# Opening of a hybrid decoder step: gains from one row, weight pieces in another order, normalisation of the second block on another engine

## The edit

Both gains come as one row of 2 x 1024 values; TensorE spreads it over 128 partitions by matmuls with a column of ones, VectorE copies out the norm gain and ScalarE the final gain. The convolution weights, pool scales and the samples' convolution state come as one array. The zb piece is split in two, and the weight transfers are issued earlier in GpSimd's program. The first four tiles are normalised, transposed and evacuated in halves, with the evacuations of the first half on ScalarE and of the second on VectorE, placed behind the squares and normalisations of later tiles. Fifteen matmuls on zeros, in groups of four, three, two, four and two, stand between TensorE's opening operations. The samples' v projections come after all four of block 0. Tiles 4 to 7 are normalised on VectorE and transposed between the output projections of block 0, and their x loads wait for later weight pieces.

```diff
-W_PIECES = [[(COL_V + 128 * g, 128)] for g in GS_DOWN] + [[(COL_ZB, 512)]] + [
+W_PIECES = [[(COL_V + 128 * g, 128)] for g in GS_DOWN] + [[(COL_ZB + 256, 256)], [(COL_ZB, 256)]] + [
...
-    sc_d = din("sc", [128, 4, 2 * NS]).ap()
-    ng_d = din("ng", [128, D]).ap()
+    gains_d = din("gains", [1, 2 * D]).ap()
-    cw_d = din("cw", [128, 12]).ap()
+    const_d = din("consts", [128, 16 + 8 * NS]).ap()
-    psc_d = din("psc", [128, 4]).ap()
-    fg_d = din("fg", [128, D]).ap()
...
+        gains_row = mix[0:1, :, :].rearrange("p k t -> p (k t)").bitcast(F32)
-        pO0b3 = pO[0].bitcast(BF16)[:].rearrange("p (k t) -> p k t", k=NKC)
+        first_banks = [[pT[:, 0:512], pO[0].bitcast(BF16)[:, 0:512]],
+                       [pW.bitcast(BF16)[:, 0:512], pO[1].bitcast(BF16)[:, 0:512]]]
...
+            def spread_gains(i):
+                pe.wait_ge(m_g, 16)
+                pe.wait_ge(p_id.sem, p_id.n("ones"))
+                t.matmul(pP[i][:, :], lhsT=ones[:, :], rhs=gains_row[:, i * 512:(i + 1) * 512], start=True,
+                         stop=True).then_inc(pe_g.up(i), 1)
+
+            def keep_busy(n):
+                pe.wait_ge(d_init.sem, d_init.n("zeros"))
+                for _ in range(n):
+                    t.matmul(pP[3][:, :], lhsT=hT[1][:, 1, 0:128], rhs=hT[1][:, 0, :], start=True, stop=True)
+
+            def first_transposes(gs):
+                pe.wait_ge(p_id.sem, p_id.n("bf"))
+                if gs >= 2:
+                    pe.wait_ge(a_ev.sem, a_ev.n(gs - 2))
+                    pe.wait_ge(d_ev.sem, d_ev.n(gs - 2))
+                for h in range(2):
+                    pe.wait_ge(d_xs.sem, d_xs.n((gs, h)))
+                    for kc in range(4 * h, 4 * h + 4):
+                        ins = t.transpose(out=first_bank(gs, h)[:, kc - 4 * h, :], in_=xsb[gs % 2][:, kc * 128:(kc + 1) * 128],
+                                          identity=ident_bf[:, :])
+                    ins.then_inc(pe_tr.up((gs, h)), 1)
...
-            for gs in range(4):
-                transposes(gs, gs % 2, alt=(gs % 2 == 1))
+            keep_busy(4)
+            spread_gains(0)
+            spread_gains(1)
+            keep_busy(3)
+            first_transposes(0)
+            spread_gains(2)
+            keep_busy(2)
+            first_transposes(1)
+            keep_busy(4)
+            first_transposes(2)
+            keep_busy(2)
+            spread_gains(3)
+            first_transposes(3)
             for g in GS_DOWN:
                 project(0, "v", g)
-                if g == 3:
+                if g == 1:
                     transposes(16, 0)
+            for g in GS_DOWN:
                 project(S, "v", g)
...
-                if j > 0:
-                    transposes(3 + j, j % 2)
-            transposes(7, 0)
             project_out(0, 0, first=True)
             pool_map_sample()
+            transposes(4, 1)
             project_out(0, 1)
+            transposes(5, 0)
             project_out(S, 16)
+            transposes(6, 1)
             project_out(0, 2)
+            transposes(7, 0)
             project_out(0, 3)
...
-            for gs in SUBS[:5]:
-                square("x", gs)
-            evacuate(0)
-            evacuate(2)
+            square("x", 0)
+            square("x", 1)
+            square("x", 2)
+            first_evacuate(0)
+            square("x", 3)
+            first_evacuate(1)
+            first_evacuate(2)
+            first_evacuate(3)
+            square("x", 16)
+            take_fgb(2)
+            take_fgb(3)
...
+            t.memset(hT[1][:, 0:2, :], 0.0).then_inc(d_init.up("zeros"), 1)
-            normalise(0, 0)
-            normalise(1, 1)
-            evacuate(1)
-            normalise(2, 0)
-            normalise(3, 1)
-            evacuate(3)
+            for i in range(2):
+                dve.wait_ge(pe_g.sem, pe_g.n(i))
+                t.tensor_copy(out=gb[:, i * 512:(i + 1) * 512], in_=pP[i][:, :]).then_inc(d_g.up(i), 1)
+            first_normalise(0)
+            for gs in range(3):
+                first_normalise(gs + 1)
+                first_evacuate(gs)
+            first_evacuate(3)
             normalise(16, 0)
...
+            normalise(4, 1)
+            normalise(5, 0)
             residual(0)
             for g in GS_DOWN:
                 pool_out(S, g, pW[:, g * 64:(g + 1) * 64], (S, "all"))
             residual(1)
             out_norm(0)
+            normalise(6, 1)
             residual(16)
             out_norm(1)
+            normalise(7, 0)
...
             rstd("x", 0)
+            w_piece(0)
             rstd("x", 1)
-            pool.wait_ge(*x_landed(2))
-            w_piece(0)
+            w_piece(1)
             rstd("x", 2)
+            w_piece(2)
+            w_piece(3)
             rstd("x", 3)
-            for k in range(1, 4):
-                w_piece(k)
+            w_piece(4)
+            w_piece(5)
+            w_piece(6)
             t.dma_start(out=pw[:], in_=pw_d).then_inc(m_pw, 16)
             rstd("x", 16)
-            w_piece(4)
-            w_piece(5)
+            w_piece(7)
+            w_piece(8)
+            w_piece(9)
             for g in GS_DOWN:
                 window_sums(0, g)
-                if g > 0:
-                    w_piece(9 - g)
...
-            rstd("x", 4)
-            normalise(4, 1)
-            rstd("x", 5)
-            normalise(5, 0)
-            rstd("x", 6)
-            normalise(6, 1)
-            rstd("x", 7)
-            normalise(7, 0)
+            for gs in range(4, 8):
+                rstd("x", gs)
...
-            load_x(0)
-            t.dma_start(out=gb[:], in_=ng_d).then_inc(m_g, 16)
-            for gs in (1, 2, 3, 16):
+            t.dma_start(out=gains_row, in_=gains_d).then_inc(m_g, 16)
+            for gs in (0, 1, 2, 3, 16):
                 load_x(gs)
-            t.dma_start(out=cw[:], in_=cw_d).then_inc(m_const, 16)
-            t.dma_start(out=psc[:], in_=psc_d).then_inc(m_const, 16)
+            t.dma_start(out=consts[:], in_=const_d).then_inc(m_const, 16)
             t.dma_start(out=v_ext_s[:, :, 0:240], in_=sp_d).then_inc(m_sp, 16)
-            t.dma_start(out=cu_ext_s[:, :, 0:32], in_=sc_d).then_inc(m_sc, 16)
-            t.dma_start(out=fgb[:], in_=fg_d).then_inc(m_const, 16)
-            sp.wait_ge(m_w[4], 16)
+            sp.wait_ge(m_w[7], 16)
             load_x(4)
             load_x(5)
-            sp.wait_ge(m_w[5], 16)
+            sp.wait_ge(m_w[8], 16)
             load_x(6)
             load_x(7)
```

More of the change, by code:

```diff
@@ L133, in build_program @@
         fgb = sb("fgb", [128, D])
-        cw = sb("cw_sb", [128, 12])
-        psc = sb("psc_sb", [128, 4])
+        consts = sb("consts_sb", [128, 16 + 8 * NS])
+        cw = consts[:, 0:12]
+        psc = consts[:, 12:16]
+        sc = consts[:, 16:16 + 8 * NS].rearrange("p (j n) -> p j n", j=4)
         ident_bf = sb("ident_bf", [128, 128], BF16)
@@ L138, in build_program @@
         neghalf = sb("neghalf", [128, 1])
+        ones = sb("ones_row", [1, 128])
         tmpfix = sb("tmpfix", [128, 16])
@@ L221, in build_program @@
         for b in range(4):
-            CHUNKS += [(x, "v", g) for g in GS_DOWN for x in GROUP[b]]
+            CHUNKS += [(x, "v", g) for x in GROUP[b] for g in GS_DOWN]
             CHUNKS += [(x, "zb", g) for g in GS_DOWN for x in GROUP[b]]
@@ L228, in build_program @@
         OUTS = [0, 1, 16, 2, 3] + list(range(4, 16))
+        HALVES = [(gs, h) for gs in range(4) for h in range(2)] + [16] + list(range(4, 16))
         BG = [(x, g) for b in range(4) for x in GROUP[b] for g in GS_DOWN]
@@ L236, in build_program @@
         SQ += [("x", gs) for gs in range(12, 16)] + [("h", gs) for gs in range(8, 16)]
-        pe_tr = Count(sem("pe_tr"), SUBS)
+        pe_g = Count(sem("pe_g"), range(4))
+        pe_tr = Count(sem("pe_tr"), HALVES)
         pe_ch = Count(sem("pe_ch"), CHUNKS)
@@ L244, in build_program @@
         a_sq = Count(sem("a_sq"), SQ)
-        a_ev = Count(sem("a_ev"), [gs for gs in SUBS if gs not in (1, 3)])
+        a_g = Count(sem("a_g"), [2, 3])
+        a_ev = Count(sem("a_ev"), SUBS)
         a_ch = Count(sem("a_ch"), [c for c in CHUNKS if c[1] in ("v", "zb", "u", "za")])
         a_t1 = Count(sem("a_t1"), BJ)
-        d_init = Count(sem("d_init"), ["halo"])
-        d_xs = Count(sem("d_xs"), [0, 1, 2, 3, 16] + list(range(8, 16)))
-        d_ev = Count(sem("d_ev"), [1, 3])
+        d_init = Count(sem("d_init"), ["zeros", "halo"])
+        d_sc = Count(sem("d_sc"), ["in"])
+        d_g = Count(sem("d_g"), [0, 1])
+        d_xs = Count(sem("d_xs"), HALVES)
+        d_ev = Count(sem("d_ev"), range(4))
         d_ch = Count(sem("d_ch"), [c for c in CHUNKS if c[1] in ("c", "b")])
@@ L260, in build_program @@
         d_own = Steps(sem("d_own"))
-        p_id = Count(sem("p_id"), ["neghalf", "bf"])
+        p_id = Count(sem("p_id"), ["neghalf", "ones", "bf"])
         p_rx = Count(sem("p_rx"), SUBS)
-        p_xs = Count(sem("p_xs"), range(4, 8))
```

(66 more changed lines are left out.)

13 lines of the change are left out of this document (7 added, 6 removed).

## The program it belongs to

```python
def _rmsnorm(x, g):
    r = lax.rsqrt(jnp.mean(x * x, axis=-1, keepdims=True) + EPS)
    return (x * r) * g

def _mixer(h, conv_buf, pool_buf, n_past, w_in, conv_w, pool_w, pool_scale, w_out):
    b_g, c_g, u, z_a, v, z_b = split(h @ w_in)          # 1024 -> 6 x 512
    cu = c_g * u
    up = concat([conv_buf, cu], axis=1)
    yc = conv_w[0] * up[:, 0:s] + conv_w[1] * up[:, 1:s+1] + conv_w[2] * up[:, 2:s+2]
    y_a = b_g * yc * silu(z_a)
    vp = concat([pool_buf, v], axis=1)
    # four groups of 128 channels, trailing windows 2, 4, 8, 16
    pooled = (window_sum(vp, w) / count - v) @ pool_w[group]
    y_b = pooled * pool_scale * silu(z_b)
    return concat([y_a, y_b]) @ w_out

h = x + _mixer(_rmsnorm(x, norm_g), ...)
y = _rmsnorm(h, final_g)
```

## Where the time went without the edit

| what | value |
|---|---|
| time, median of 3 runs | 289.8 us (289.74 to 290.72) |
| time of the profiled execution | 290.36 us |
| span of its slowest core (core 1) | 288.8 us |
| spans of the 8 cores | 283.5 to 288.8 us |
| PE busy | 250.0 us (87%) |
| DVE busy | 159.5 us (55%) |
| ACT busy | 104.0 us (36%) |
| POOL busy | 110.6 us (38%) |
| PE busy between 0 and 20 us | 2.6 us |
| PE busy between 20 and 40 us | 13.0 us |
| PE busy between 40 and 60 us | 20.0 us |
| DMA share between 5 and 75 us | 0.86 to 1.19 of the 16 engines |

### Its profile

The page is one execution under the profiler, slowest core; times in us unless marked ns, Lnnn a source line. Parts: engine busy times, 40 slices in busy tenths (PEclk is TensorE's granted clock), DMA queues, the critical chain, the costliest instruction groups (busy, mean ns, idle before and its releaser), DMA issues.

```text
span 288.8 us, 4473 instructions; the slowest of 8 cores (283.5 to 288.8 us)
## 1 busy us (share of the span) xinstructions
PE 250.0 (87%) x1388; PEld 118.3 (41%) x1388; DVE 159.5 (55%) x256; ACT 104.0 (36%) x185; POOL 110.6 (38%) x153
## 2 busy tenths in 40 slices
PE   0237669998989999999998999999989999999890
PEld 0223325544544444444443444444434444444330
DVE  0342360368665763488755743787557414555573
ACT  3171203443542356434332366054323432222131
POOL 0274985088651229860001289800012693000121
PEclk9999959999999999999999999999999999999997
DMA  6989999999600559000000790000003400000033
GB/s 162 253 177 148 162 179 205 204 206 208 127 0 3 188 191 311 9 0 2 1 2 0 260 314 10 0 1 0 3 0 124 169 4 0 2 0 1 0 138 158
DMA packets 10648, 28.33 MB, mean 98 GB/s; under 512 B 3712, under 2 KB 4736, under 8 KB 9728
## 3 DMA queue, kind: packets, MB, share of 16 engines
q1 hardware_dynamic: 8512, 19.51, 21.1%
q0 software_dynamic: 2112, 8.52, 18.1%
HBM read 27.30 MB, written 9.24 MB: 127 GB/s over the span
## 4 chain that ended last, share of the span: by engine, by line
PE 65%; POOL 10%; DMA 10%; DVE 5%; issue 5%; ACT 2%; SPq 1%; DVEq 0%; POOLq 0%; ACTq 0%
PE pP L336 43%; PE pO L378 19%; DMA w_in_bf<-w_in 6%; DMA xt<-xp 4%; POOL s2buf L774 4%; POOL s4buf L774 2%; DVE hsb L646 1%; PE pT L315 1%; POOL s8buf L774 1%; ACT junk L438 1%; POOL rx L732 1%; POOL s16buf L774 1%; POOL rx L729 1%; DVE A L625 1%; PE pW L346 1%
## 5 line engine op out<-in xcount | busy, mean ns | idle before, releaser
L336 PE MATMUL pP<-hT,w_in_bf 128*128 128x512 bf16 x768 | 176.5, 384 | 7.1 <-DMA w_in_bf<-w_in 5.1
L336 PEld LDWEIGHTS pP<-hT,w_in_bf 128*128 128x128 bf16 x768 | 74.1, 99 | 93.7 <-issue 11.6
L378 PE MATMUL pO<-w_out_bf,mix 128*128 128x512 bf16 x256 | 57.0, 379 | 3.4 <-DVE hsb L646 3.0
L729 POOL TENSOR_SCALAR rh<-ssh 128x1 f32<-128x1 f32 (+1 forms) x17 | 3.2, 190 | 130.3 <-ACT junk L438 130.3
L378 PEld LDWEIGHTS pO<-w_out_bf,mix 128*128 128x128 bf16 x256 | 24.3, 98 | 34.1 <-issue 6.5
L438 ACT ACTIVATE junk<-hsb 128x1024 bf16<-128x1024 f32 (+1 forms) x17 | 18.0, 1057 | 49.2 <-DVE hsb L646 49.2
L646 DVE TENSOR_TENSOR hsb<-pO,xt 128x512 f32<-128x512 f32 x32 | 21.7, 689 | 20.2 <-PE pO L378 20.0
L490 ACT ACTIVATE sa<-pP 128x512 f32<-128x512 f32 x16 | 9.6, 597 | 46.9 <-PE pP L336 46.9
L620 DVE TENSOR_TENSOR sa<-pP,sa 128x512 f32<-128x512 f32 x16 | 11.0, 690 | 27.7 <-PE pP L336 27.7
L655 DVE SCALAR_TENSOR_TENSOR hsb<-hsb,rh,fgb 128x1024 f32<-128x1024 f32 (+1 forms) x17 | 22.4, 1315 | 5.3 <-POOL rh L732 5.3
L566 DVE SCALAR_TENSOR_TENSOR xsb<-xt,rx,gb 128x1024 bf16<-128x1024 f32 x12 | 16.7, 1392 | 13.8 <-POOL rx L732 13.8
(11 more groups left out here) (71 smaller groups left out, 206.8 us busy)
## 6 DMA issues: line engine op xcount, KB each, us to landing
xt<-xp SPq DMA_DIRECT2D x16, 512.0 KB, 6.1
yp<-hsb SPq DMA_DIRECT2D x16, 512.0 KB, 2.9
w_in_bf<-w_in POOLq DMA_DIRECT2D x5, 1024.0 KB, 22.3
w_out_bf<-w_out POOLq DMA_DIRECT2D x2, 1024.0 KB, 36.9
w_in_bf<-w_in POOLq DMA_DIRECT2D x4, 256.0 KB, 6.9
gb<-ng SPq DMA_DIRECT2D x1, 512.0 KB, 6.8
fgb<-fg SPq DMA_DIRECT2D x1, 512.0 KB, 12.4
v_ext_s<-sp SPq DMA_DIRECT2D x1, 480.0 KB, 12.5
```

The costliest lines, as they stand in the source:

```text
L336: ins = t.matmul(bank[:, 0:n], lhsT=w_in[:, off + kc * width:off + kc * width + 128], rhs=hT_of(b)[:, kc, 0:n], start=(kc == 0), stop=(kc ...
L378: ins = t.matmul(pO[h][0:m, :], lhsT=mix_of(b)[:, kc, c0:c0 + m], rhs=w_out[:, h, kc, :], start=(i == 0), stop=(i == 7))
L729: t.tensor_scalar(out=dst[0:m, gs:gs + 1], in0=src[0:m, gs:gs + 1], scalar1=1.0 / D, scalar2=EPS, op0=ALU.mult, op1=ALU.add).then_inc(p_ow ...
```

## Timing with the edit

The kernel now needs 2.9% less time.

The changed kernel takes 281.8 us (median of 4 runs, 280.59 to 283.04) against 290.2 us for the kernel before: ratio 0.971, 95% interval 0.966 to 0.976, 8.4 us faster. The profiled execution took 283.04 us with a span of 281.2 us on its slowest core, core 7; the other seven cores lie between 276.6 and 277.5 us. It is the slowest of the four executions; in the other three the slowest core took 279.0 to 280.1 us. Before, the cores were spread over 283.5 to 288.8 us.

The account below looks back on a forecast made before the run. TensorE is busy nearly without a break from 40 us, so zb's start and losses behind block 0 count: 8.3 us gained less 1.3 us lost is 7.0 us, 289.8 to 282.8 us, range 279.8 to 286.3 us.

Parts of the forecast that it names:

- Two gains of 512 KB at 250 GB/s are 4.2 us: Saturated transfers before the first zb projection: dropping the two spread gains, 512 KB each, saves 4.2 us at about 250 GB/s.
- The slices at 41 and 112 GB/s hold the small states and constants: Slow transfer slices in the opening: they hold small states and constants, now fewer packets, saving about 1 us more, an estimate.
- Half a zb piece brings the first half 3.1 us earlier: First zb weights: half a piece instead of a whole one at about 165 GB/s lands 3.1 us earlier still.
- the sum: Whole kernel: 8.3 us gained by zb's start and slow start, less 1.3 us lost, gives 7.0 us, 289.8 to 282.8 us.
- Zb starts at 31 us, and half of the 1.7 us of slow start comes back: TensorE's first zb projection: starts 7.5 us earlier, at 31 us; with half the slow start regained, 8.3 us in all.
- the rival that the prediction named for a slower kernel: Opening and block 0: early weights delay x3, zeros hold up transposes, squares wait for x4 to x7; near 291.5 us; chance 0.04.
- The later pieces come faster than TensorE uses them: Weight transfers after the first zb: later pieces arrive faster than TensorE uses them; no separate loss was given.
- Net 1.3 us lost behind block 0: Output projections: two normalisations of 1.28 us delay the first residual, two more slow projections, a 1.26 us wait goes; net 1.3 us lost.

## Afterwards

### Why the prediction was right

**The outcome.** The forecast was 282.8 us, in a range of 279.8 to 286.3 us; measured were 281.8 us. The main cause is that the zb projections no longer wait for their weights: they start at 29.4 us instead of 38.5 us on the slowest cores, because the two gains no longer travel in 128 copies (1 MB less) and because GpSimd issues the weight transfers earlier (zb's at 14.3 to 18.0 us, against 18.6 to 22.2 us). The row needs the early issue. In the kernel before, the gains as a row alone left the time at 290.1 us (ratio 0.9995); the row and the early issue together made it 285.2 us, 5.9 of the 8.4 us. Taken back singly from the changed kernel, the megabyte costs 5.0 us (287.5 us) and the early issue 3.7 us (286.0 us). What the early issue brings without the row was not measured.

**"Two gains of 512 KB at 250 GB/s are 4.2 us."** The size was about right (5.0 us with the megabyte transferred again) and the condition was missing. The step took every saved byte for saved time, since the transfers were busy up to zb. They are busy only as long as something is queued: GpSimd issued the weights behind the landing of x2 and the root of x3. With the gains as a row and this order, the transfer engines of the slowest core had little to do from about 16 to 18.5 us; five of the eight cores show such a stretch, of 1.2 to 2.5 us. The Trainium skill says in "DMA: Bandwidth & Descriptors", section "Anatomy of one DMA — SWDGE (gpsimd) path", that the transfer engines do not wait on semaphores but only work off their queues, and that any wait is the issuing sequencer's. The trace agrees: in the kernel before GpSimd issues a weight piece at 14.82 us, right after an idle time of 2.63 us that ended with the landing of x2, and three more only at 18.66 us.

**"The slices at 41 and 112 GB/s hold the small states and constants."** Half wrong. On the core shown the first of them holds such a gap in the queue: between 18.75 and 20.75 us no slice of 0.25 us is busy 70% or more, and one is hardly busy at all. Behind it, up to 23.75 us, the engines are busy for the greater part and move little, which small transfers would explain. With the small constants as they were, but the weights issued early and the gains as a row, the gap is gone on the slowest core (no 0.25 us slice between 14 and 24 us is busy less than 70%, but for the last). Of the saving forecast here, 1 us, it is not known what the joined constants brought; the gap could have been read off GpSimd's issue times in the trace of before.

**"Half a zb piece brings the first half 3.1 us earlier."** It did not count. The v projections end at 29.4 us, and zb as one transfer had landed by then on seven of eight cores, with a wait of 0.28 us on the eighth. In the sum its place is taken by what the early issue saved, 3.7 us by the run that took it back, to which the forecast gave no term.

**"Zb starts at 31 us, and half of the 1.7 us of slow start comes back."** It starts at 29.39 us, and the slow start is gone at both places (v at 222 ns a matmul, the first zb 1.89 us). The matmuls on zeros do this at a price: without them three v take 0.9 to 1.8 us longer on the eight cores but start 1.1 to 2.4 us earlier on seven of them, and the kernel is only 0.6 us slower, within the intervals. That the matmuls on zeros hold up the transposes is a part of the rival that the prediction named for a slower kernel, and it is there.

**"The later pieces come faster than TensorE uses them."** Right for the weights of the rounds (one wait of 0.26 us on the slowest core, none on the others), wrong for the x tiles, which load behind them; this is the largest loss that the sum did not hold. TensorE's lead grew to 13.4 us by the last round of block 0. On the slowest core ScalarE then waited 3.85 us for x5, in order before the evacuation that TensorE needed. That was 1.99 us of wait, and the next projections took 2.71 and 2.56 us instead of 1.89 us. This too is a part of the rival named for a slower kernel, at some 3.5 us (1.99 + 0.82 + 0.67) on one core instead of the whole gain; two more cores waited 1.50 and 1.68 us. w_out came late as well: seven cores waited 0.9 to 1.8 us for it, until 72.3 to 73.6 us. That cost nothing by itself, because VectorE was later still (next step).

**"Net 1.3 us lost behind block 0."** The place was right and the size too small. From the end of the projections to block 1 all eight cores take 22.9 us, where it was 20.7 us: 2.2 us lost. Two normalisations ahead of the first residual do move it, by 3.2 us against the start of the first output projection (6.7 us behind it instead of 3.5 us), where the forecast had about 1.5 us; since the wait of 1.26 us and two groups of transposes ahead of that projection are gone, 0.8 us of it are left at the second one. The other 1.3 us are three groups of transposes that now stand between the output projections, for which the forecast had no term.

**The sum** was met in part by luck. TensorE's lead was 13.4 us where the forecast had 8.3 us: it began 1.6 us earlier at zb, and the rounds became shorter (transposes and GpSimd's normalisations out of them, the slow start of zb gone). What was given back was 5.8 us where the forecast had 1.3 us. The two errors, 5.1 and 4.5 us, nearly cancel.

**What stays open.** The other 2.5 us between the two parts together (285.2 us) and the whole change (281.8 us), taken by the ratios to the kernel before on the same chip, were not divided among the halves, the zeros, the joined constants and the moved normalisations. The split of zb was not tried with everything else unchanged: the kernel made for it moved the pooling weights' transfer as well. Whether the early issue helps by filling idle transfer engines, or because zb's weights then stand ahead of other transfers, is not shown: both came with it.

### What to carry to other kernels

Bytes taken out of a saturated opening were worth time here only when the next transfers were already queued (nothing off the time without, 5.9 us with): look at the issuing engine's timeline, and at what it waits for before each issue, ahead of pricing bytes. A dip in the transfer rate is either small transfers or an empty queue; the busy share in short slices tells which. When one engine's lead grows past what its suppliers gained, expect the next wait at their end: here the load of x5, and VectorE with two normalisations ahead of the residual, took back 5.8 us of 13.4 us. And a wait in the profile is not yet a cost: the wait for w_out stood on seven cores, and the eighth, without it, was no faster through the output projections.

### What the runs showed of the hardware that was not expected

- The profile's granted clock did not show the slow start of v: in the kernel before it is 1.00 from 22 to 26 us, while the first eight v matmuls took 3.49 us, 436 ns each, twice the 222 ns of the changed kernel. At the first zb it did show: 0.50 from 38 to 42 us. So at v the granted clock stands at the upper of the two levels (1.2 and 2.4 GHz) while the matmuls take twice their time, and no run shows which of the two misleads; for pricing, the length of a known matmul is what counts.
- Much the same wait did not always end at the same level. With zb as one transfer, TensorE was busy 2.71 us between 80 and 85 us, and the next output projection took 6.57 us at a granted clock of 0.50; in the changed kernel, after the same two waits of 1.67 and 1.19 us, it took 3.61 us. The windows of the kernel with zb as one transfer (length, then busy us of PE, PEld, DVE, ACT and POOL, granted clock, DMA share, GB/s):

```profile
80.00:85.00 5.00, 2.71 (x21) 1.26 (x19) 4.55 (x10) 0.00 (x0) 1.56 (x3) 0.99 0.00 0
85.00:90.00 5.00, 4.29 (x11) 1.53 (x12) 2.54 (x7) 2.06 (x3) 0.74 (x2) 0.50 0.00 0
```

- TensorE waited 3.2 to 5.5 us on every core for a transfer of 128 KB (the pooling weights) that was issued behind a weight piece of 1024 KB instead of ahead of it; in the changed kernel, with the zb weights in halves, it did not wait for it on any core.
